# Input groups of three feed-forwards by seven half-sized products, on one Trainium2 core

## The chip, the core and the metric

The program runs on one core of one Trainium2 chip. The metric is the device time of one execution, in microseconds (us). TensorE (PE) multiplies, VectorE (DVE) and ScalarE (ACT) do elementwise work, GpSimd (POOL) some sums, and SyncE (SP) issues the DMAs. Every engine works through its own queue in order and waits on semaphores.

## What is computed

A model of three blocks on x of 512 tokens by 1024, all in float32. The first two (`DEPTH` = 2) are alike: a gated feed-forward, a mixing sublayer (retention and attention), and a second gated feed-forward. The third has a mixing part with a memory and a feed-forward with a squared ReLU. The change is in the feed-forwards:

```python
def swiglu(h, w_in, w_out):
    gu = h @ w_in
    a, b = gu[..., :D_FF], gu[..., D_FF:]
    return (jax.nn.silu(a) * b) @ w_out

for l in range(DEPTH):
    x = x + 0.5 * swiglu(rmsnorm(x, norm_ffn1[l]), w_ffn1_in[l], w_ffn1_out[l])
    h = rmsnorm(x, norm_mix[l])
    x = x + mixing_sublayer(h, w_in[l], b_forget[l], ret_norm[l], w_o_ret[l], w_o_fox[l], w_out[l])
    x = x + 0.5 * swiglu(rmsnorm(x, norm_ffn2[l]), w_ffn2_in[l], w_ffn2_out[l])
```

 `D_FF` is 2816, so `w_in` has 2 x 22 tiles of 128 columns. The third block ends with `x + jnp.square(jax.nn.relu(hm @ w_mlp_in)) @ w_mlp_out`, with 4096 hidden columns.

## The kernel before

**Three passes.** Activations lie transposed in SBUF, 128 features by 512 tokens for a tile. Each operand is kept as two rounded parts, `hi` and `lo`, so that one product of a weight tile and an activation tile is three matmuls of 512 columns into one PSUM bank: hi by hi, lo by hi, hi by lo (L1657).

**Units and groups.** Weights come in units of 128 x 1024 float32 (512 KB). A unit is what PE works on at a time. `unit` (from L1620) of the PE program runs 24 matmuls for one. An input group (`gemm`) computes two output tiles from all 8 input tiles: two units, 48 matmuls, two PSUM banks. The groups of a gated feed-forward alternate: two tiles of the silu half, then the two tiles that they gate. A feed-forward runs in two pieces (`ffn_pieces`), of 12 and of 10 hidden tiles: first all input groups of the piece (12 or 10), then the output groups, which read `hid_hi` and `hid_lo` and add to x.

**The way of a unit.** SP loads it into one of three `raw` buffers. ACT copies it rounded into `w_hi` (L1689), and DVE subtracts for `w_lo` (L2075). There are three `w_hi` and `w_lo` buffers (`SPLIT`), and the split of unit i+2 is in the tail of unit i (`AHEAD`), so it can start when PE has finished unit i-1 and must be done when PE starts unit i+2. PE waits for `lo_split`.

**The way of a result.** A finished group is evicted in the tail of the next unit. `evict_silu`: DVE multiplies the bank with the row scale `rstd_b` into `silu_t` (L2358), ACT applies the silu (L1813). `evict_hidden`: for each of two tiles DVE multiplies with `rstd_b` into `tmp` (L2220) and with `silu_t` (L2231), ACT rounds into `hid_hi` (L1819), and DVE subtracts for `hid_lo` (L2086).

**What sets the order.** A class `Plan` builds a list of beats (one beat per unit) before any instruction is issued. Each beat has a `tail`, a list of items; each engine's program walks the beats and issues its part of every item in that order. `hooks` and `timed` put further items (statistics, spreads, memory tiles) in tails.

The names that the change touches: `HID` (hidden tiles with room), `ffn_pieces`, `feed_forward`, `gemm`, `split_unit` of ACT and DVE, `load_unit` and `load_tables` of SP, and `prepare_memory`.

## Time and profile before

| | us |
|---|---|
| median of three runs | 3125.79 (3125.71 to 3126.05) |
| the profiled execution, span from first to last instruction | 3124.5 |
| PE busy | 3108.5 (99% of the span), 14334 matmuls |
| DVE busy | 1536.1 (49%) |
| ACT busy | 1097.2 (35%) |
| POOL busy | 253.3 (8%) |
| DMA | 97 GB/s on average |

The profiled execution's own time from start to end on the device is not given apart from its span; the span lies 1.3 us under the median of the runs. The page gives for each engine how long it was busy, and for each group of instructions busy time, mean time of one, and the idle time in front of them with what ended it. Matmuls overlap: a matmul of 512 columns is shown with 390 ns, but the next one starts 227 ns after it, so only starts tell what PE spends on one. PE stands at full clock in all 40 slices of the page.

### The profile page before, as it was taken

To read this page: it belongs to the slowest core of one execution; us is meant where nothing else is said; L and a number is where in the kernel's file an instruction comes from. 1 tells how busy PE (TensorE), PEld (TensorE's weight loads), DVE (VectorE), ACT (ScalarE), POOL (GpSimd) and SP (SyncE) were. 2 spreads that over 40 slices of the span, in tenths; PEclk is the share of its full clock that TensorE was granted. 3 is DMA by queue.
4 is the path that set the end of the run, shared out by engine and by line. 5 is a ranking of instruction groups with operands and counts; after the bars stand their busy time and mean duration, and the time that the engine had idled before them with its cause. 6 is when DMAs were issued, how large, how long until landed. Compare 5 with 4: busy or idle time off the path is not lost.

```text
span 3124.5 us, 35882 instructions
## 1 busy us (share of the span) xinstructions
PE 3108.5 (99%) x14334; PEld 2531.9 (81%) x14334; DVE 1536.1 (49%) x2472; ACT 1097.2 (35%) x1536; POOL 253.3 (8%) x223
## 2 busy tenths in 40 slices
PE   9999999999999999999999999999999999999998
PEld 7888887788888888888877788888888877888887
DVE  6434436565443444344456555434556555564352
ACT  5323335333322332233344333322456433332222
POOL 0000104102000010000022011000201000110001
PEclk9999999999999999999999999999999999999999
DMA  5333322222433233333222233233332333333332
GB/s 155 95 96 97 131 88 68 75 81 95 140 96 96 91 105 95 101 95 115 95 75 68 69 105 110 95 95 97 105 107 78 97 96 100 101 95 95 101 94 74
DMA packets 95044, 302.01 MB, mean 97 GB/s; under 512 B 11088, under 2 KB 21456, under 8 KB 94300
## 3 DMA queue, kind: packets, MB, share of 16 engines
q1 hardware_dynamic: 94880, 299.73, 30.8%
q8 instruction: 114, 1.87, 0.2%
q14 instruction: 50, 0.41, 0.0%
HBM read 297.54 MB, written 5.29 MB: 97 GB/s over the span
## 4 chain that ended last, share of the span: by engine, by line
PE 99%; DMA 0%; DVE 0%; ACT 0%; issue 0%; SPq 0%; POOL 0%; POOLq 0%; ACTq 0%; DVEq 0%
PE bank L1657 93%; PE score_ps L1483 1%; PE out_ps L1516 1%; PE turn_ps L1494 1%; PE out_ps L1535 1%; PE score_ps L1525 1%; PE score_ps L1557 1%; PE score_ps L1607 0%; PE turn_ps L1503 0%; PE out_ps L1568 0%; PE turn_ps L1432 0%; PE turn_ps L1414 0%; DMA raw<-w_ffn_in 0%; PE out_ps L1595 0%; PE score_ps L1585 0%; DMA rgw<-rg_in 0%
## 5 line engine op out<-in xcount | busy, mean ns | idle before, releaser
L2075 DVE TENSOR_TENSOR w_lo<-raw,w_hi 128x1024 fp32r<-128x1024 f32 (+1 forms) x548 | 674.5, 1231 | 1188.1 <-ACT w_hi L1689 1187.6
L1657 PE MATMUL bank<-in_hi,w_hi 128*128 128x512 f32 x2704 | 1077.5, 398 | 1.0 <-DVE in_lo L2081 1.0
L1657 PE MATMUL bank<-in_hi,w_lo 128*128 128x512 f32 x2704 | 1054.4, 390 | 0.0
L1657 PE MATMUL bank<-in_lo,w_hi 128*128 128x512 f32 x2704 | 1053.7, 390 | 0.0
L1689 ACT ACTIVATE w_hi<-raw 128x1024 fp32r<-128x1024 f32 (+1 forms) x548 | 567.3, 1037 | 1095.7 <-PE bank L1657 1089.0
L1657 PEld LDWEIGHTS bank<-in_hi,w_hi 128*128 128x128 f32 x2704 | 507.9, 188 | 125.5 <-issue 20.9
L1657 PEld LDWEIGHTS bank<-in_hi,w_lo 128*128 128x128 f32 x2704 | 507.5, 188 | 108.2
L1657 PEld LDWEIGHTS bank<-in_lo,w_hi 128*128 128x128 f32 x2704 | 508.2, 188 | 103.5 <-issue 2.4
L1657 PE MATMUL bank<-hid_hi,w_hi 128*128 128x512 f32 x960 | 373.4, 389 | 0.0
L1657 PE MATMUL bank<-hid_lo,w_hi 128*128 128x512 f32 x960 | 373.4, 389 | 0.0
L1657 PE MATMUL bank<-hid_hi,w_lo 128*128 128x512 f32 x960 | 373.4, 389 | 0.0
L1989 POOL TENSOR_TENSOR ssum<-ssum,tmp 128x512 f32<-128x512 f32 x55 | 77.3, 1406 | 1773.9 <-ACT tmp L1700 1771.1
L1657 PEld LDWEIGHTS bank<-hid_hi,w_hi 128*128 128x128 f32 x960 | 180.2, 188 | 37.4
L1657 PEld LDWEIGHTS bank<-hid_hi,w_lo 128*128 128x128 f32 x960 | 180.2, 188 | 37.4
L1657 PEld LDWEIGHTS bank<-hid_lo,w_hi 128*128 128x128 f32 x960 | 180.2, 188 | 37.3
L1819 ACT ACTIVATE hid_hi<-tmp 128x512 fp32r<-128x512 f32 x120 | 76.0, 634 | 196.4 <-DVE tmp L2231 144.5
L2220 DVE TENSOR_TENSOR tmp<-bank,rstd_b 128x512 f32<-128x512 f32 x204 | 136.1, 683 | 18.0 <-PE bank L1657 15.4
L2086 DVE TENSOR_TENSOR hid_lo<-tmp,hid_hi 128x512 fp32r<-128x512 f32 x120 | 82.6, 689 | 5.9
L1813 ACT ACTIVATE silu_t<-silu_t 128x512 f32<-128x512 f32 x88 | 53.9, 632 | 80.7 <-DVE silu_t L2358 80.7
L1657 PE MATMUL bank<-mrg_hi_t,w_hi 128*128 128x512 f32 x192 | 74.9, 390 | 0.0
L1657 PE MATMUL bank<-mrg_hi_t,w_lo 128*128 128x512 f32 x192 | 74.7, 389 | 0.0
L2241 DVE SCALAR_TENSOR_TENSOR xT<-bank,xT 128x512 f32<-128x512 f32 x104 | 66.8, 683 | 13.2 <-PE bank L1657 13.2
(339 smaller groups left out, 2590.0 us busy)
## 6 DMA issues: line engine op xcount, KB each, us to landing
raw<-w_ffn_in SPq DMA_DIRECT2D x175, 512.0 KB, 3.5
raw<-w_mix SPq DMA_DIRECT2D x90, 512.0 KB, 3.5
raw<-w_ffn_out SPq DMA_DIRECT2D x80, 512.0 KB, 3.5
raw<-w_mixb SPq DMA_DIRECT2D x58, 512.0 KB, 3.6
raw<-w_mlp_in SPq DMA_DIRECT2D x32, 512.0 KB, 3.5
raw<-w_mlp_out SPq DMA_DIRECT2D x32, 512.0 KB, 3.5
raw<-w_w_out SPq DMA_DIRECT2D x16, 512.0 KB, 3.5
raw<-w_ffn_out SPq DMA_DIRECT2D x16, 256.0 KB, 2.7
```

The source lines that it names most:

```text
L1483: mm = pe.matmul(score[k][:, 0:keys], DST["fq"][hp][64 * k:64 * k + 64, i * P:(i + 1) * P], DST["fk"][hp][64 * k:64 * k + 64, 0:keys], sta ...
L1494: mm = pe.transpose(turn_ps[:, b * P:(b + 1) * P], p[:, b * P:(b + 1) * P], ident[:])
L1516: mm = pe.matmul(out_ps[64 * k:64 * k + 64, i * P:(i + 1) * P], fv[:, b, h * FDH:(h + 1) * FDH], pt[:, b * P:(b + 1) * P], start=b == 0, s ...
L1657: mm = pe.matmul(ps, lhs, rhs, start=first and step == 0, stop=last and step == 2, skip_group_check=True)
L1689: act.activation(w_hi[:, i % SPLIT, cut], raw[:, i % RAW, cut], ACT.Copy).then_inc(S_["hi_split"], 1)
L1813: act.activation(b, b, ACT.Silu).then_inc(S_["silu"], 1)
L1819: act.activation(SRC["hid"][0][part["h"]], tmp[part["t"].b], ACT.Copy).then_inc(S_["hid_hi"], 1)
L1989: pool.tensor_tensor(dst, dst, tmp[s["place"].b][:, 0:n], ALU.add).then_inc(S_["ssum_add"], 1)
L2075: dve.tensor_tensor(w_lo[:, i % SPLIT, cut], raw[:, i % RAW, cut], w_hi[:, i % SPLIT, cut].bitcast(F32), ALU.subtract).then_inc(S_["lo_spl ...
L2086: dve.tensor_tensor(SRC[name][1][j], x, SRC[name][0][j].bitcast(F32), ALU.subtract).then_inc(S_[name + "_lo"], 1)
L2220: dve.tensor_tensor(tmp[t.b], product(it, o), RSTD["rstd"], ALU.mult).then_inc(S_["dve_evict"], 1)
L2241: dve.scalar_tensor_tensor(x, product(it, part["o"]), it["scale"], x, ALU.mult, ALU.add).then_inc(S_["dve_evict"], 1)
```

## The change

In three feed-forwards (`ffn2_in0`, `ffn1_in1`, `ffn2_in1`) some input groups are computed by seven products of half size, after Strassen and Winograd. The 2 output tiles, the 8 input tiles (two halves of 4) and the 512 tokens (`LEFT` and `RIGHT`, 256 each) make a 2 x 2 by 2 x 2 block product. Seven products, each of one output tile, 4 input tiles and 256 tokens, are 84 matmuls of 256 columns. Which groups: `by_products`; from group 4 on in the piece of twelve and from group 0 in the piece of ten, three of every four, but not the last two of a piece: 5 and 6 of 22. `ffn1_in0` and `mlp_in` have none.

What it adds:

- **Forms.** Sums and differences of activation blocks, made once per feed-forward (`make_forms`): eight scaled copies on ACT, four sums and four low halves of 1024 columns on DVE, four high halves on ACT, spread over the first ten beats.
- **Weight sums.** Four per group, on DVE, 512 columns each, `t1` to `t4` (`st_sum`), in the raw buffers; the split then takes 3584 columns in six pieces where it took 2048 in two.
- **Four beats per group** where there were two units: beat 1 `left_first`, `left_last`; beat 2 `difference`, `second`; beat 3 `third`; beat 4 `right_last`, `fourth`. Beat 3 of a group is put behind beat 1 of the next one, and beat 4 behind its beat 2. `second`, `third` and `right_last` go on accumulating in the bank of `left_first`, so each waits until ACT has copied the value before it (`m1`, `u2`, `u3`), and `fourth` waits for DVE's combination `c22`.
- **Copies and combinations.** Four copies of 256 columns from PSUM on ACT (`st_copy`), three combinations of 256 columns on DVE (`st_combine`); in the tail of a beat of products they stand before the split, in the tail of a unit behind it. Then the two tiles are finished as one instruction of 1024 columns: `finish_silu` or `finish_hidden`, `hidden_high`, `hidden_low`. A plain hidden group whose silu pair is not finished yet is evicted behind that pair's `finish_silu`.
- **Room.** `HID` falls from 16 to 12, so `mlp_in` and `mlp_out` run in three pieces (12, 10, 10) and not in two of 16. Four more raw buffers; seven PSUM banks while products run. `decay` is loaded for each block and not once, and the memory tiles are prepared in the last output stage, two per hook.

The diff, cut to this:

```diff
-HID = 16
+HID = 12
+QUARTER = UNIT // 2
+LEFT, RIGHT = slice(0, S // 2), slice(S // 2, S)
+FORMS = ("difference", "second", "third", "fourth")
+MORE_RAW = 4
+PLAIN_FIRST = {"ffn1_in0": (12, 10), "ffn2_in0": (4, 0), "ffn1_in1": (4, 0), "ffn2_in1": (4, 0), "mlp_in": (6, 5, 5)}
...
-    half = (n_hidden // 2 + 1) // 2 * 2
-    return [(0, half), (half, n_hidden - half)]
+    n = -(-n_hidden // HID)
+    out, first = [], 0
+    for i in range(n):
+        count = 2 * -(-((n_hidden - first) // 2) // (n - i))
+        out.append((first, count))
+        first += count
+    return out
+def by_products(name, piece, n_groups):
+    return [PLAIN_FIRST[name][piece] <= i < n_groups - 2 and i % 4 != 3 for i in range(n_groups)]
...
+    def product_beat(self, pieces, products):
+        i = self.units()
+        beat = dict(i=i, early=[], slots=[], tail=[], pieces=pieces, products=products, load=None, half=None)
+        self.beats.append(beat)
+        self.inp.through = i + 1
+        self.into = beat["tail"]
+        self.flush()
+        self.item("split_hi", i=i + AHEAD)
+        self.item("split_lo", i=i + AHEAD)
+        beat["split_end"] = len(beat["tail"])
+        if self.hooks:
+            self.hooks.popleft()()
+        for fn in self.timed.pop(i, ()):
+            fn()
+        self.run_later()
+        return beat
+    def run_later(self):
+        todo, self.later = self.later, []
+        for fn in todo:
+            fn()
...
+    def seven_products(self, name, out, finish):
+        if not self.many_banks:
+            self.open_banks()
+        self.groups += 1
+        i = self.units()
+        at = self.cursor.get(name, 0)
+        self.cursor[name] = at + 2 * P * UNIT
+        first, second = [self.load(i, name, at + k * P * UNIT, UNIT, self.stage_start) for k in range(2)]
+        st = dict(first=first, second=second, e0=i, out=out)
+        sums = self.bank_over.take(1)
+        plain = self.bank_over.take(1)
+        self.weight_sums(st, self.beats[-2], "t1", "t2")
+        def product(form, at, bank, start, *waits):
+            return dict(form=form, at=at, bank=bank[0], start=start, waits=waits, st=st,
+                        over=self.bank_over.overs(bank) if start else [], version=self.form_at(form))
+        def piece(at, src, off, ready, n=QUARTER):
+            return dict(at=at, n=n, src=src, off=off, ready=ready)
+        self.product_beat([piece(0, first, 0, None, UNIT)],
+                          [product("left_first", 0, sums, True), product("left_last", QUARTER, plain, True)])
+        def after_first(units=self.units()):
+            self.copy_out(st, "m1", units, sums[0], 0, LEFT)
+            self.combine(st, "c11", units, plain[0], 0, LEFT, "m1", "add")
+            self.bank_over[plain] = ("st_combined", st["c11"])
+        self.waiting.append(after_first)
+        if self.left:
+            self.left.popleft()()
+        self.weight_sums(st, self.beats[-1], "t3", "t4")
+        apart = self.bank_over.take(1)
+        self.product_beat([piece(0, first, 0, "t1"), piece(QUARTER, "t2", 0, "t2")],
+                          [product("difference", 0, apart, True), product("second", QUARTER, sums, False, "m1")])
+        def after_second(units=self.units()):
+            self.copy_out(st, "u2", units, sums[0], 1, LEFT)
+        self.waiting.append(after_second)
+        def third():
+            self.product_beat([piece(0, second, 0, "t3")], [product("third", 0, sums, False, "u2")])
+            def after_third(units=self.units()):
+                self.copy_out(st, "u3", units, sums[0], 1, RIGHT)
+                self.combine(st, "c22", units, apart[0], 1, RIGHT, "u3", "subtract")
+            self.waiting.append(after_third)
+        def fourth():
+            first["last"] = second["last"] = self.units()
+            self.product_beat([piece(0, first, QUARTER, "t4"), piece(QUARTER, second, QUARTER, None)],
+                              [product("right_last", 0, sums, False, "u3"), product("fourth", QUARTER, apart, False, "c22")])
+            def after_fourth(units=self.units()):
+                self.copy_out(st, "c21", units, sums[0], 0, RIGHT)
+                self.bank_over[sums] = ("st_copied", st["c21"])
+                self.combine(st, "c12", units, apart[0], 1, LEFT, "u2", "subtract")
+                self.bank_over[apart] = ("st_combined", st["c12"])
+                self.later.append(lambda: finish(st))
+            self.waiting.append(after_fourth)
+        if self.left:
+            self.left.popleft()()
+        self.left.extend([third, fourth])
...
+        for n, work in enumerate((lambda: values(range(4)), lambda: values(range(4, DT)), lambda: form("difference"),
+                                  lambda: form("second"), lambda: split("difference"), lambda: split("second"),
+                                  lambda: form("third"), lambda: split("third"), lambda: form("fourth"),
+                                  lambda: split("fourth"))):
+            self.after(n + 1, work)
...
+            def finish_silu(st, j, awaiting=awaiting):
+                awaiting.remove(j)
+                st["v"], st["silu"] = self.add("dve_evict"), self.add("silu")
+                self.item("finish_silu", st=st, rstd=self.vals["rstd", "rstd"])
+                self.vals["silu", j] = self.vals["silu", j + 1] = st["silu"]
+            def finish_hidden(st, j, first=first, held=held):
+                h = j - (n_hidden if gated else 0)
+                st["v"], st["gated"] = self.add("dve_evict"), self.add("gated")
+                it = self.item("finish_hidden", st=st, gated=gated, rstd=self.vals["rstd", "rstd"], silu=None)
+                if gated:
+                    it["silu"], it["b"] = self.vals["silu", h], held[h]
+                    held[h].over_at("gated", st["gated"])
+                    held[h + 1].over_at("gated", st["gated"])
+                def high():
+                    st["hi"] = self.add("hid_hi")
+                    self.item("hidden_high", st=st, h=h - first, hid_units=self.hid_open)
+                    self.later.append(low)
+                def low():
+                    st["lo"] = self.add("hid_lo")
+                    self.item("hidden_low", st=st, h=h - first)
+                    self.hid.ready[h - first] = self.hid.ready[h - first + 1] = st["lo"]
+                    for place in st["out"]["places"]:
+                        place.over_at("hid_lo", st["lo"])
+                self.later.append(high)
...
+            groups = swiglu_groups(first, n) if gated else pairs(first, n)
+            seven = by_products(w_in, piece, len(groups))
+            if any(seven) and not made:
+                made = True
+                self.make_forms()
+            for tiles, by_seven in zip(groups, seven):
+                if not by_seven:
+                    self.gemm(w_in, DT, [tiles], self.inp, evict_in, fresh=tiles is groups[0])
+                    continue
+                j = tiles[0]
+                in_silu = gated and j < n_hidden or not gated and (j // 2) % 2
+                ring = "silu" if in_silu else "tmp"
+                places = (self.silu if in_silu else self.tmp).take_pair()
+                out = dict(ring=ring, b=places[0].b, places=places, overs=[p.over for p in places if p.over])
+                if gated and j < n_hidden:
+                    held[j], held[j + 1] = places
+                    awaiting.add(j)
+                    self.seven_products(w_in, out, lambda st, j=j: finish_silu(st, j))
+                else:
+                    self.seven_products(w_in, out, lambda st, j=j: finish_hidden(st, j))
...
+            def products(b):
+                i = b["i"]
+                pe.wait_ge(S_["lo_split"], i + 1)
+                for part in b["products"]:
+                    for name, value in part["over"]:
+                        pe.wait_ge(S_[name], value)
+                    for which in part["waits"]:
+                        pe.wait_ge(S_["st_combined" if which == "c22" else "st_copied"], part["st"][which])
+                    if formed.get("form_lo", 0) < part["version"]:
+                        formed["form_lo"] = part["version"]
+                        pe.wait_ge(S_["form_lo"], part["version"])
+                    ps = bank[part["bank"]][:, 0:S // 2]
+                    for k in range(TT):
+                        hi, lo = moving(part["form"], k)
+                        at = slice(part["at"] + k * P, part["at"] + (k + 1) * P)
+                        wh, wl = w_hi[:, i % SPLIT, at], w_lo[:, i % SPLIT, at]
+                        for step, (x, y) in enumerate(((hi, wh), (lo, wh), (hi, wl))):
+                            mm = pe.matmul(ps, y, x, start=part["start"] and k == 0 and step == 0,
+                                           stop=k == TT - 1 and step == 2, skip_group_check=True)
+                mm.then_inc(S_["unit_used"], 1)
...
+                elif kind == "st_combine":
+                    dve.wait_ge(S_["unit_used"], it["units"])
+                    dve.wait_ge(S_["st_copied"], it["st"][it["copied"]])
+                    dve.tensor_tensor(half_out(it), half_bank(it), half_out(it),
+                                      ALU.add if it["op"] == "add" else ALU.subtract).then_inc(S_["st_combined"], 1)
+                elif kind == "st_sum":
+                    st, which = it["st"], it["which"]
+                    if which == "t1":
+                        dve.wait_ge(S_["lo_split"], st["e0"] + 1)
+                        dve.wait_ge(S_[f"unit_loaded_{st['second']['slot']}"], st["second"]["landed"])
+                    elif which == "t2":
+                        dve.wait_ge(S_["st_sum"], st["t1"])
+                    elif which == "t4":
+                        dve.wait_ge(S_["st_sum"], st["t2"])
+                    dst, x, y = sum_of(st, which)
+                    dve.tensor_tensor(dst, x, y, ALU.add).then_inc(S_["st_sum"], 1)
+                elif kind == "finish_silu":
+                    pair = out_pair(it["st"]["out"])
+                    dve.wait_ge(S_["rstd"], it["rstd"])
+                    dve.wait_ge(S_["st_copied"], it["st"]["c21"])
+                    dve.wait_ge(S_["st_combined"], it["st"]["c12"])
+                    dve.tensor_tensor(pair, pair, rstd_twice, ALU.mult).then_inc(S_["dve_evict"], 1)
+                elif kind == "finish_hidden":
+                    pair = out_pair(it["st"]["out"])
+                    dve.wait_ge(S_["rstd"], it["rstd"])
+                    dve.wait_ge(S_["st_copied"], it["st"]["c21"])
+                    dve.wait_ge(S_["st_combined"], it["st"]["c12"])
+                    dve.tensor_tensor(pair, pair, rstd_twice, ALU.mult).then_inc(S_["dve_evict"], 1)
+                    dve.wait_ge(S_["dve_evict"], it["st"]["v"])
```

Where it moves instructions, three places.

ACT, in `ffn2_in0` before, around the eviction of a hidden group (`w_hi` splits, `silu_t` evict_silu, `hid_hi` evict_hidden):

```order
L1689 ACTIVATE w_hi<-raw 128x1024 [waits unit_used,unit_loaded_0]
L1813 ACTIVATE silu_t<-silu_t 128x512 [waits dve_evict] x2
L1689 ACTIVATE w_hi<-raw 128x1024 [waits unit_used,unit_loaded_1]
L1689 ACTIVATE w_hi<-raw 128x1024 [waits unit_used,unit_loaded_2]
L1819 ACTIVATE hid_hi<-tmp 128x512 [waits unit_used,gated] x2
L1689 ACTIVATE w_hi<-raw 128x1024 [waits unit_used,unit_loaded_0]
```

One eviction stands between two splits, and nothing that PE waits for at once is behind it but the split of two units later.

ACT, in `ffn2_in0` now, at the first group by seven after the plain hidden group (L2183 is `st_copy`, L2187 `finish_silu`, L2176 `evict_hidden`):

```order
L2183 ACTIVATE silu_t<-bank_1 128x256 [waits unit_used]
L2045 ACTIVATE w_hi<-raw_more 128x1024 [waits unit_loaded_5,unit_used]
L2187 ACTIVATE silu_t<-silu_t 128x1024 [waits dve_evict]
L2176 ACTIVATE hid_hi<-tmp 128x512 [waits unit_used,gated] x2
L2183 ACTIVATE silu_t<-score_ps 128x256 [waits gated,unit_used]
L2045 ACTIVATE w_hi<-raw_more 128x512 [waits st_sum,unit_used]
```

The first row is `c21` of the silu pair before; the fifth is `m1` of the new group, for which its product `second` waits, and it stands behind the silu and both `hid_hi`.

DVE, at the same place now (L2459 low splits, L2768 weight sums, L2774 `finish_silu`, L2611 and L2622 `evict_hidden`, L2756 `st_combine`):

```order
L2459 TENSOR_TENSOR w_lo<-raw_more,w_hi 128x1024 [waits hi_split]
L2768 TENSOR_TENSOR raw_more<-raw_more 128x512
L2768 TENSOR_TENSOR raw_more<-raw_more,second_sum 128x512 [waits st_sum]
L2768 TENSOR_TENSOR raw_more<-raw_more 128x512 [waits unit_loaded_6,lo_split]
L2768 TENSOR_TENSOR second_sum<-raw_more 128x512 [waits st_sum]
L2774 TENSOR_TENSOR silu_t<-silu_t,rstd_b 128x1024 [waits st_combined,st_copied,rstd]
L2611 TENSOR_TENSOR tmp<-bank,rstd_b 128x512 [waits hid_lo,unit_used,rstd]
L2622 TENSOR_TENSOR tmp<-tmp,silu_t 128x512 [waits silu,dve_evict]
L2611 TENSOR_TENSOR tmp<-bank,rstd_b 128x512 [waits ssum_add]
L2622 TENSOR_TENSOR tmp<-tmp,silu_t 128x512 [waits silu,dve_evict]
L2477 TENSOR_TENSOR hid_lo<-tmp,hid_hi 128x512 [waits hid_hi] x2
L2756 TENSOR_TENSOR silu_t<-score_ps,silu_t 128x256 [waits st_copied,unit_used]
```

A split, four sums and a scaling of 1024 columns now stand in front of the eviction of the plain group, and the eviction in front of the new group's first combination.

## Rows read from the trace of the kernel before

**Rows 1.** The page: busy time and share of the span; the chain's shares.
```profile
PE 3108.5 (99%) x14334; PEld 2531.9 (81%) x14334; DVE 1536.1 (49%) x2472; ACT 1097.2 (35%) x1536; POOL 253.3 (8%) x223
...
PE 99%; DMA 0%; DVE 0%; ACT 0%; issue 0%; SPq 0%; POOL 0%; POOLq 0%; ACTq 0%; DVEq 0%
```
**Rows 2.** The chain in order of time: start us, us, what.
```profile
783.13 353.65 PE bank L1657 x1560
...
1143.15 353.65 PE bank L1657 x1560
```
**Rows 3.** Who waited for whom: us in total, times, longest us.
```profile
DVE w_lo L2075 <- ACT w_hi L1689: 1187.6, 487, 8.0
ACT w_hi L1689 <- PE bank L1657: 1089.0, 319, 4.9
```
**Rows 4.** Windows: stretch, us, PE PEld DVE ACT POOL busy, PEclk, DMA, GB/s.
```profile
780.00:900.00 120.00, 120.00 (x533) 99.33 (x533) 55.24 (x68) 38.21 (x46) 0.00 (x0) 1.00 0.39 123
```
**Rows 5.** Timeline of PE, memory projection: start us, us, instruction.
```profile
2241.12 0.28 PE L1657 MATMUL bank<-mem_hi_t,w_hi 128*128 128x256 f32 x1
...
2246.87 0.40 PE L1657 MATMUL bank<-in_hi,w_hi 128*128 128x512 f32 x1
```
**Rows 6.** Groups of DVE and ACT by form: busy us, mean ns, idle before.
```profile
L2075 DVE TENSOR_TENSOR w_lo<-raw,w_hi 128x1024 fp32r<-128x1024 f32 x523 | 656.6, 1256 | 1158.5 <-ACT w_hi L1689 1158.0
...
L2445 DVE TENSOR_TENSOR p<-score_ps,decay 128x256 f32<-128x256 f32 x8 | 3.4, 421 | 4.7 <-PE score_ps L1525 4.7
...
L1689 ACT ACTIVATE w_hi<-raw 128x1024 fp32r<-128x1024 f32 x523 | 551.9, 1056 | 1055.8 <-PE bank L1657 1049.1 <-DMA raw<-w_ffn_in 4.8
...
L1689 ACT ACTIVATE w_hi<-raw 128x512 fp32r<-128x512 f32 x25 | 15.7, 628 | 39.9 <-PE bank L1657 39.9
...
L1891 ACT ACTIVATE pt<-turn_ps 128x256 f32<-128x256 f32 x16 | 6.0, 377 | 4.4 <-PE turn_ps L1503 4.4
```
**Rows 7.** Timelines of DVE, then ACT, at a hidden group's eviction.
```profile
833.33 1.23 DVE L2075 TENSOR_TENSOR w_lo<-raw,w_hi 128x1024 fp32r<-128x1024 f32 x1 [4.21 <-ACT w_hi L1689]
834.47 0.68 DVE L2220 TENSOR_TENSOR tmp<-bank,rstd_b 128x512 f32<-128x512 f32 x1
835.19 0.69 DVE L2231 TENSOR_TENSOR tmp<-tmp,silu_t 128x512 f32<-128x512 f32 x1
835.80 0.68 DVE L2220 TENSOR_TENSOR tmp<-bank,rstd_b 128x512 f32<-128x512 f32 x1
...
837.24 0.63 ACT L1819 ACTIVATE hid_hi<-tmp 128x512 fp32r<-128x512 f32 x1 [0.69 <-DVE tmp L2231]
```
**Rows 8.** Timeline of ACT behind the beat that begins at 2241.12.
```profile
2241.38 1.06 ACT L1689 ACTIVATE w_hi<-raw 128x1024 fp32r<-128x1024 f32 x1 [1.66 <-PE bank L1657]
```
**Rows 9.** Windows of PE at the program's end: us, PE busy, PEclk, DMA, GB/s.
```profile
3112.00:3113.00 1.00, 0.00 (x0) 1.00 0.00 0
...
3114.00:3116.00 2.00, 1.41 (x7) 0.50 0.00 0
```
**Rows 10.** Timeline of PE: four identity matmuls and what follows, twice.
```profile
2252.35 0.60 PE L1414 MATMUL turn_ps<-ident,ssum 128*128 128x128 f32 x4
2252.70 0.48 PE L1657 MATMUL bank<-in_hi,w_hi 128*128 128x512 f32 x1
...
3114.59 1.09 PE L1432 MATMUL turn_ps<-ident,col 128*128 128x128 f32 x4 [2.72 <-DVE col L2112]
3115.47 1.06 PE L1432 MATMUL score_ps<-ident,col 128*128 128x128 f32 x4
```
**Rows 11.** Timeline of PE at the program's start.
```profile
1.05 6.31 PE L1669 MATMUL turn_ps<-ones 128*128 128x128 f32 x28 [1.05 <-DVE ones L2524]
...
7.43 0.39 PE L1657 MATMUL bank<-in_lo,w_hi 128*128 128x512 f32 x1
```
**Rows 12.** A memory tile's low half (ns min/median/max); DMA issues (us to landing).
```profile
L2461 DVE SCALAR_TENSOR_TENSOR mem_lo_t<-memx,vec,mem_hi_t x8: 479/960/961, 1916.7 to 1955.7; 128x256 fp32r<-128x256 f32 x8
...
decay<-decay_in SPq DMA_DIRECT2D x1, 1024.0 KB, 4.9
```

More of the change, by code:

```diff
@@ L136, in grow, with __init__, take, overs @@
         self.over += [None] * by
+class Banks:
+    def __init__(self, n):
+        self.free, self.over = deque(range(n)), {}
+    def take(self, n, low=False):
+        if low:
+            self.free = deque(sorted(self.free, key=lambda b: b >= 4))
+        return tuple(self.free.popleft() for _ in range(n))
+    def overs(self, banks):
+        return sorted({self.over[b] for b in banks if b in self.over})
+    def __setitem__(self, banks, over):
+        for b in banks:
+            self.over[b] = over
+            self.free.append(b)
 class Source:
@@ L272, in gemm, with load, place_loads @@
             self.waiting.append(finish)
+    def load(self, i, name, at, cols, more=0):
+        self.loads.append(dict(beat=i, name=name, at=at, cols=cols, last=None, more=more))
+        return self.loads[-1]
+    def place_loads(self):
+        slots = [dict(over=None, last=b - RAW, uses=0) for b in range(RAW + MORE_RAW)]
+        for ld in self.loads:
+            if ld["more"]:
+                for s in slots[RAW:]:
+                    if s["last"] < ld["more"] - 1:
+                        s["over"], s["last"] = ("unit_used", ld["more"]), ld["more"] - 1
+            b = min(range(RAW + MORE_RAW if ld["more"] else RAW), key=lambda k: slots[k]["last"])
+            s = slots[b]
+            assert s["last"] < ld["beat"]
+            s["uses"] += 1
+            ld.update(slot=b, over=s["over"], landed=16 * s["uses"])
+            s["over"], s["last"] = ("lo_split", ld["last"] + 1), ld["last"]
@@ L1119, in build @@
         self.n_units = self.units()
+        self.place_loads()
         return self
@@ L2572, in starts, with in_pieces @@
     return [[first_col + t * P for t in g] for g in groups]
+def in_pieces(name, groups):
+    out = []
+    for piece, g in enumerate(groups):
+        out.append((0, DT, [tuple(c) if seven else c for c, seven in zip(starts(0, g), by_products(name, piece, len(g)))]))
+    return out
 def plans():
```

306 lines of the change are left out of this document (241 added, 65 removed).

## The prediction

> **What bounds the kernel now.** I read the engine shares and the chain that ended last first: TensorE (PE) is busy 99% of the span and is 99% of the chain [rows 1]. The chain in order of time then shows that no feed-forward stage contains a gap: one piece runs 353.65 us with 1560 matmuls of 512 columns, 226.7 ns from start to start, and the next stage has another like it [rows 2]. So only two things can change the time: the array time that is issued, and new gaps between matmuls. The waits say how far the other engines are from being late: ScalarE (ACT) waits 1089.0 us for PE to free a split buffer, VectorE (DVE) waits 1187.6 us for ACT [rows 3]. In 120 us of a feed-forward DVE is busy 55 us and ACT 38 [rows 4]. Their spare time is large as a sum; what the change needs from them, though, is speed at single points, so I also read how they answer one group, instruction by instruction [rows 7].
>
> **What the products save.** A group of two output tiles is 48 matmuls of 512 columns; by seven products it is 7 x 12 = 84 of 256. The trace has 256-column matmuls with the same three passes in the memory projection: 48 of them, each with its own weight load, start between 2241.12 and 2246.87, which is 119.8, say 120 ns each [rows 5]. A group costs 48 x 226.7 = 10.88 us before and 84 x 120 = 10.08 us after: 0.80 us saved. Of 22 groups 11 change (5 in the piece of twelve, 6 in the piece of ten), in three feed-forwards: 33 groups, **-26.4 us**. The saving is 7% and not 12% because both widths carry the same 13 ns over one column per cycle at 2.4 GHz (213.3 and 106.7 ns). The Trainium skill (TensorE: Matmul & The Clock Gate, "Back-to-back issue gap") gives N/2.4 + 2.5 ns for one matmul; by that the groups would be 10.36 and 9.17 us and the saving 39 us. The rows here show the larger cost at both widths, so they stand.
>
> **What the engines get to do.** DVE starts the next instruction 0.09 us before the last one's end: 1.14 us for 1024 columns, 0.60 for 512 [rows 7], and 0.33 for 256 out of PSUM (0.42 less 0.09) [rows 6]. Per group by seven: splitting 3584 columns in six pieces 4.14, four weight sums 2.4, three combinations 1.0, then 1.14 (silu) or 3.42 (hidden), so 8.7 or 11.0 us; a plain hidden group takes 6.0. Silu, hidden, silu by seven and one plain hidden: 8.7 + 11.0 + 8.7 + 6.0 = 34.4 us of 3 x 10.08 + 10.88 = 41.1. DVE is 84% busy and not the bound, but both queues are in order, and a beat is now 2.88 or 1.44 us where it was 5.44. ACT's answer to the end of a beat starts 0.26 us after it [rows 5, 8]; a 256-column copy takes it 0.38, a 512 or 1024 split 0.63 or 1.06 [rows 6]. I walked these queues with those numbers.
>
> **Place 1, the beat after a plain group; twice per feed-forward.** The order of the change shows the queue: ACT has, in front of the copy of the first product ("m1"), the silu of the pair before the last, then both `hid_hi` of the plain hidden group; DVE has split, four sums, a 1024-wide scaling and only then that group's eviction. Count from the start of beat 1 of the group: ACT splits until 1.7; DVE 1.7 to 2.85 the low half, four sums to 5.35, scaling to 6.6; ACT silu 6.6 to 7.7; DVE's first product with silu 7.7 to 8.4, second pair's scaling and product to 9.7; ACT second `hid_hi` to 10.35, m1 to 10.7. PE runs beat 1 (2.88) and `difference` (1.44) and then stands before `second`, which accumulates in the bank that m1 reads, from 4.3 to 10.7: **6.4 us**. Before, this chain (scaling 834.47 to second `hid_hi` 837.87, 3.4 us) ran inside a 5.44 us unit with nobody waiting [rows 7]. Six places: +38.4 us.
>
> **Place 2, a silu pair finished between two groups by seven; three per feed-forward.** In beat 1 DVE must end the low split of beat 2 (3.2 us, since ACT begins its high half only at 0.6) before it scales the pair (4.3); ACT's silu ends at 5.4, m1 at 5.8, the high split of beat 4 at 7.0, its low split at 8.3. Beat 4 was due at 7.2. **1.1 us** each, nine times: +9.9.
>
> **Place 3, the first group by seven of the piece of twelve; once per feed-forward.** The forms' last sums and splits (1.23 us on DVE, 1.06 on ACT each) share the queues with the eviction of the plain group: m1 0.7 us late, the split of beat 3 and the copy before it 1.7, the next beat 1.1. **3.5 us** each: +10.5.
>
> **The clock.** At the end of the program PE stood still for 2.72 us, and the granted clock went from 1.00 to 0.50, that is from 2.4 to 1.2 GHz [rows 9, 10]. A gap of 6.4 us after place 1 should do the same. The price at the low level: four identity matmuls start 0.88 us before the next instruction at 0.50, and 0.35 us before it at full clock [rows 10], so I take twice 120 ns for the half products. What follows a return to work no row shows. From below the price is nothing; from above it is half of the 6.31 us of matmuls that stand at the program's start before matmuls of 0.39 us, the full pace, follow [rows 11], 3.2 us. I take the middle, 1.6: 6 x 1.6 = +9.6. The Trainium skill (TensorE: Matmul & The Clock Gate, "What's actually happening") has the clock halved after an idle stretch and restored only after a busy one, which speaks against any change that opens long gaps; with that rule the sum is 3168, without it 3158.
>
> **At nothing.** The feed-forwards' 33 x 2 weight loads keep their bytes; `decay` is loaded once more (4.9 us, on SP behind a wait, with four units of loads ahead of it) [rows 12]. Form values and first forms lie in plain units where DVE idles over half. The memory tiles move from eight units of the input stage to four of the last output stage: two in a unit of 2.7 or 5.4 us, each 0.96 us on DVE [rows 12] and about as much on ACT. The last feed-forward has three pieces instead of two: the same 1536 matmuls and four more evictions of two tiles, each as long on DVE as two scalings in rows 7, under 1.4 us. If any of these covers failed, the next late thing would be a low split, at 1 us or so: I allow -1 to +6 us.
>
> **Sum.** 3125.8 - 26.4 + 38.4 + 9.9 + 10.5 + 9.6 = 3167.8, forecast **3168 us**. The profiled execution has a span of 3124.5; the median 3125.79 is 1.3 above it, and I carry that unchanged.
>
> **Rivals.**
> - *Array time wins, on the other side: faster.* If the place-1 wait is not there (the sums and the scaling of the pair finished a beat earlier than I walk, so m1 is out in time), only places 2 and 3 remain: 3125.8 - 26.4 + 20.4 = 3120. For it: DVE is idle half of the time now [rows 4] and the change puts copies first in beats of products. Against it: in this beat m1 stands in the tail of beat 2, behind the tail of beat 1 with the eviction. It decides at 1.0 us per place: six waits under that keep the sum below 3125.8. Chance 0.12, with values down to 3099 when nothing waits.
> - *The clock does not fall, or comes back at once:* 3158. The gap contains 6.4 us of a silent PE, over twice the 2.72 us at the end, so I give it 0.18.
> - *DVE becomes the bound.* If its overlap of 0.09 us is lost wherever it waits, and some instructions run as the slow ones of the trace do (the 1024 split has a mean of 1256 ns [rows 6] against the 1.23 us of the walk), the four groups cost about 40 us of 41.1 and the queue has no slack to catch up in: some 1.5 us more in each of the 11 stretches of three groups by seven, 3168 + 17, 3185. Chance 0.12.
> - *The change does not issue fewer columns.* It does by its order: 84 rows of 256 columns in a group. No chance given.
> - *Forecast:* 0.56; 0.02 that it all cancels.
>
> **How the numbers follow.** A change under 0.2% (6 us) can't be told from none here. Faster takes the first rival: 0.12; the same: 0.02; slower the rest, 0.86. The range must reach both slower rivals: its low end is 3158 less 1.5 us less at each of six places and a few us in places 2 and 3, 3142; its high end 3168 plus the full bound of the clock (+9.6) plus the allowance and a part of the DVE case, 3188. Left out are the first rival and a few per cent above.
>
> **What would show it.** Right: 256-column matmuls 120 ns apart, 2772 of them; PE idle of some 50 to 65 us, six waits near 6 us that end on ACT's PSUM copy, and the granted clock at 0.50 behind them; ACT waiting for DVE's `tmp` product in front of them. Step by step wrong: a spacing above 130 ns takes the whole saving; no wait over 3 us for a copy means place 1 was mis-walked; clock at 1.00 in all slices means no clock cost; DVE over 90% in the product stretches and waits on low splits everywhere mean the third rival. The prediction as a whole is wrong if the time is below 3142.

## The result, and the profile after

| | before | after |
|---|---|---|
| median of four runs each | 3125.89 (3125.71 to 3126.05) | 3168.46 (3167.89 to 3168.89) |
| span of the profiled execution | 3124.5 | 3167.1 |
| mean granted clock of PE | 0.998 | 0.992 |

The ratio is 1.0136, with a 95% interval of 1.0122 to 1.015: the change makes the kernel 42.6 us slower, although PE works off fewer columns. The page after, engine shares and then the shares of the chain, against [rows 1]:

```profile
PE 3100.6 (98%) x15522; PEld 2579.8 (81%) x15522; DVE 1743.5 (55%) x2815; ACT 1213.1 (38%) x1808; POOL 252.8 (8%) x223
...
PE 94%; DVE 2%; ACT 2%; issue 2%; DMA 0%; SPq 0%; POOL 0%; POOLq 0%; ACTq 0%; DVEq 0%
```

PE has 1188 more matmuls, 33 groups times 36 (84 instead of 48). DVE has 207 us more to do and ACT 116. The chain that was 99% PE now leaves it for 6% of the span. The averages tell nothing of where: no engine but PE is busy over 55%. The waits of PE do (engine, line, in brackets what it waited for: us in total, times, longest us):

```profile
PE score_ps L2003 <- ACT silu_t L2183: 37.1, 6, 6.2
PE bank L2003 <- DVE w_lo L2459: 9.5, 12, 1.5
...
PE score_ps L2003 <- DVE w_lo L2459: 1.5, 3, 0.5
PE bank L2003 <- ACT silu_t L2183: 1.4, 3, 0.5
```

L2003 is the matmul of a half-sized product, L2183 ACT's copy out of PSUM, L2459 the low half of a split. Six waits of 6.2 us for a copy make three quarters of what the half-sized products wait. This is one of them on PE (start us, us, instruction, in brackets the idle time and its releaser):

```profile
860.13 0.28 PE L2003 MATMUL bank<-form_hi_t,w_lo 128*128 128x256 f32 x1
866.59 0.58 PE L2003 MATMUL score_ps<-form_hi_t,w_hi 128*128 128x256 f32 x1 [6.18 <-ACT silu_t L2183]
866.97 0.42 PE L2003 MATMUL score_ps<-form_lo_t,w_hi 128*128 128x256 f32 x1
867.18 0.41 PE L2003 MATMUL score_ps<-form_hi_t,w_lo 128*128 128x256 f32 x1
```

From start to start it is 6.46 us where it should be 0.12, so the array loses 6.34. And here is what stood in the way, first ACT's queue, then DVE's, at the same time:

```profile
862.42 1.06 ACT L2187 ACTIVATE silu_t<-silu_t 128x1024 f32<-128x1024 f32 x1 [4.96 <-DVE silu_t L2774]
864.31 0.63 ACT L2176 ACTIVATE hid_hi<-tmp 128x512 fp32r<-128x512 f32 x1 [0.83 <-DVE tmp L2622]
865.63 0.63 ACT L2176 ACTIVATE hid_hi<-tmp 128x512 fp32r<-128x512 f32 x1 [0.69 <-DVE tmp L2622]
866.17 0.37 ACT L2183 ACTIVATE silu_t<-score_ps 128x256 f32<-128x256 f32 x1
```

```profile
857.50 1.23 DVE L2459 TENSOR_TENSOR w_lo<-raw_more,w_hi 128x1024 fp32r<-128x1024 f32 x1 [0.49 <-ACT w_hi L2045]
858.64 0.69 DVE L2768 TENSOR_TENSOR raw_more<-raw_more 128x512 f32<-128x512 f32 x1
...
861.17 1.22 DVE L2774 TENSOR_TENSOR silu_t<-silu_t,rstd_b 128x1024 f32<-128x1024 f32 x1
862.31 0.68 DVE L2611 TENSOR_TENSOR tmp<-bank,rstd_b 128x512 f32<-128x512 f32 x1
863.58 0.69 DVE L2622 TENSOR_TENSOR tmp<-tmp,silu_t 128x512 f32<-128x512 f32 x1 [0.59 <-ACT silu_t L2187]
...
864.91 0.69 DVE L2622 TENSOR_TENSOR tmp<-tmp,silu_t 128x512 f32<-128x512 f32 x1
```

The last row of ACT is the copy m1 that `second` waits for. It takes 0.37 us. It may start when beat 1 has ended, and that was 1.44 us before PE stopped at 860.25, so at 858.8. It stands behind a silu and two high halves that nobody on PE needs soon, and these wait for DVE, which has a split, four sums and a scaling first (the first `...` stands for the other three sums). ACT was idle for 6.48 us (4.96, 0.83 and 0.69) of the 8.7 before m1: a queue can be mostly idle and late.

What each of the shorter waits costs, start to start in `ffn2_in0` (the other two feed-forwards repeat it): at place 3 (the first group by seven of the piece of twelve) 0.63, 1.65 and 0.82 us, at place 2 (a silu pair finished between two groups by seven) 0.67 us three times.

The clock, in windows of PE (stretch, us, PE busy, granted clock, DMA share, GB/s):

```profile
860.50:863.50 3.00, 0.00 (x0) 1.00 0.00 0
864.00:870.00 6.00, 3.41 (x16) 0.50 0.00 1
870.50:871.50 1.00, 1.00 (x11) 1.00 0.00 0
```

In the middle of the gap it falls from 1.00 to 0.50, from 2.4 to 1.2 GHz, and the first 17 matmuls behind the gap still run at 0.50, 0.213 us from start to start and not 0.12. Added up, the starts at 0.50 come 1.8 and 1.6 us late at the two such places of this feed-forward and 2.7, 2.1, 1.9 and 1.7 at those of the other two, 11.7 us in all. The Trainium skill (TensorE: Matmul & The Clock Gate, "What's actually happening") says that an idle array is put to 1.2 GHz and that only work brings back 2.4. The trace agrees at these six gaps.

### The profile page after: what moved, and what is told of

It reads as the page before. It is cut to its first block, busy times and chain, and to the rows that moved or that the text cites. A ratio compares the mean times of both kernels' runs of the same rounds, so it can differ in the third digit from the quotient of the medians.

```text
span 3167.1 us, 39210 instructions
## 1 busy us (share of the span) xinstructions
PE 3100.6 (98%) x15522; PEld 2579.8 (81%) x15522; DVE 1743.5 (55%) x2815; ACT 1213.1 (38%) x1808; POOL 252.8 (8%) x223
## 4 chain that ended last, share of the span: by engine, by line
PE 94%; DVE 2%; ACT 2%; issue 2%; DMA 0%; SPq 0%; POOL 0%; POOLq 0%; ACTq 0%; DVEq 0%
PE bank L1974 78%; PE bank L2003 4%; PE score_ps L2003 2%; PE score_ps L1974 2%; PE out_ps L1974 1%; ACT w_hi L2045 1%; PE out_ps L2003 1%; PE score_ps L1801 1%; PE out_ps L1834 1%; DVE w_lo L2459 1%; PE turn_ps L1812 1%; DVE silu_t L2774 1%; PE score_ps L1843 1%; PE out_ps L1853 1%; DVE raw_more L2768 1%
## 5 line engine op out<-in xcount | busy, mean ns | idle before, releaser
L1974 PE MATMUL bank<-in_hi,w_hi 128*128 128x512 f32 x2056 | 825.3, 401 | 1.7 <-DVE in_lo L2472 1.7
L1974 PE MATMUL bank<-in_hi,w_lo 128*128 128x512 f32 x2056 | 802.3, 390 | 0.0
L1974 PE MATMUL bank<-in_lo,w_hi 128*128 128x512 f32 x2056 | 801.9, 390 | 0.0
L1974 PEld LDWEIGHTS bank<-in_hi,w_hi 128*128 128x128 f32 x2056 | 386.3, 188 | 100.0 <-issue 22.2
L1974 PEld LDWEIGHTS bank<-in_hi,w_lo 128*128 128x128 f32 x2056 | 385.9, 188 | 82.8
L1974 PEld LDWEIGHTS bank<-in_lo,w_hi 128*128 128x128 f32 x2056 | 386.7, 188 | 77.8 <-issue 2.4
L1974 PEld LDWEIGHTS bank<-hid_hi,w_lo 128*128 128x128 f32 x960 | 180.2, 188 | 37.1
L2459 DVE TENSOR_TENSOR w_lo<-raw_more,w_hi 128x512 fp32r<-128x512 f32 (+1 forms) x120 | 93.4, 795 | 74.7 <-ACT w_hi L2045 74.4
L2611 DVE TENSOR_TENSOR tmp<-bank,rstd_b 128x512 f32<-128x512 f32 x171 | 113.6, 684 | 23.5 <-PE bank L1974 15.5
L2176 ACT ACTIVATE hid_hi<-tmp 128x512 fp32r<-128x512 f32 x96 | 60.8, 633 | 148.9 <-DVE tmp L2622 96.1
L2003 PE MATMUL bank<-form_hi_t,w_hi 128*128 128x256 f32 x312 | 89.7, 287 | 7.8 <-DVE w_lo L2459 6.4
L2003 PE MATMUL bank<-form_lo_t,w_hi 128*128 128x256 f32 x312 | 88.2, 283 | 0.0
L2003 PE MATMUL bank<-form_hi_t,w_lo 128*128 128x256 f32 x312 | 88.2, 283 | 0.0
```

The lines of the kernel that those rows point to most:

```text
L1974: mm = pe.matmul(ps, lhs, rhs, start=first and step == 0, stop=last and step == 2, skip_group_check=True)
L2003: mm = pe.matmul(ps, y, x, start=part["start"] and k == 0 and step == 0, stop=k == TT - 1 and step == 2, skip_group_check=True)
L2176: act.activation(SRC["hid"][0][part["h"]], tmp[part["t"].b], ACT.Copy).then_inc(S_["hid_hi"], 1)
L2459: lo = dve.tensor_tensor(w_lo[:, i % SPLIT, to], source(part), w_hi[:, i % SPLIT, to].bitcast(F32), ALU.subtract)
L2611: dve.tensor_tensor(tmp[t.b], product(it, o), RSTD["rstd"], ALU.mult).then_inc(S_["dve_evict"], 1)
```

## The experiments

Medians in us. The kernel before, run beside each of them, had 3125.8 to 3126.1; the change has 3168.5. All edits are made to the changed kernel, and the diffs show their main lines.

**What does the room cost?** The change without one group by seven, and so without forms; the three pieces, the loads of `decay` and the place of the memory tiles stay as they are.

```diff
-PLAIN_FIRST = {"ffn1_in0": (12, 10), "ffn2_in0": (4, 0), "ffn1_in1": (4, 0), "ffn2_in1": (4, 0), "mlp_in": (6, 5, 5)}
+PLAIN_FIRST = {"ffn1_in0": (12, 10), "ffn2_in0": (12, 10), "ffn1_in1": (12, 10), "ffn2_in1": (12, 10), "mlp_in": (6, 5, 5)}
```

> All groups plain again, with the rest of the change kept (12 hidden tiles of room, three pieces in the last feed-forward, seven raw buffers laid out, decay loaded per block, memory tiles late). My theory, that products and the queues around them carry the whole +42.6 us: 3123 to 3130 us, no gap over 0.4 us in the feed-forwards. Rival, that part of the loss is the room (more pieces, later memory): 3131 to 3145.

Measured 3126.5 (ratio 1.0002, 0.9993 to 1.0011). The prediction's "at nothing" holds: all of the 42 us hang on the groups by seven.

**What does the clock cost?** The gap at place 1 is filled with matmuls into a spare bank; they wait for nothing and their result is not read (`restart` marks beat 2 of a group that follows a finished silu pair and a plain eviction).

```diff
+                    if part["form"] == "second" and b["restart"]:
+                        for d in range(40):
+                            hi, _ = moving(part["form"], d % TT)
+                            pe.matmul(turn_ps[:, 0:S // 2], w_hi[:, i % SPLIT, 0:P], hi, start=True, stop=True,
+                                      skip_group_check=True)
```

> Before the product second of the first group after a plain one, 40 half-sized matmuls into an unused PSUM bank, 4.8 us of array time inside the 6.4 us wait; nothing else moves. Clock theory: the wait for ACT's copy shrinks to about 1.5 us after the last dummy, the granted clock stays at 1.00 behind it, and the six places give back 1.6 to 2 us each: 3156 to 3160. Rival, that the clock costs nothing here: unchanged, 3167 to 3169.

Measured 3159.5 (3158.9 to 3160.7), 8.9 us less, 1.5 per gap. The gap from start to start is the same 6.46 us; PE does 4.96 us of useless work in it, and behind it runs at full clock:

```profile
859.57 4.96 PE L1999 MATMUL turn_ps<-form_hi_t,w_hi 128*128 128x256 f32 x40
865.91 0.39 PE L2012 MATMUL score_ps<-form_hi_t,w_hi 128*128 128x256 f32 x1 [1.38 <-ACT silu_t L2192]
866.13 0.28 PE L2012 MATMUL score_ps<-form_lo_t,w_hi 128*128 128x256 f32 x1
```

```profile
862.00:866.00 4.00, 2.62 (x23) 2.42 (x21) 3.28 (x6) 2.48 (x5) 0.00 (x0) 1.00 0.00 0
```

The granted clock is 1.00 behind all six gaps. So the 11.7 us of late starts are gone, and 8.9 arrive: this run has two waits of PE for a DVE combination that the change doesn't have, at 1009.9 and 1991.4, and they take 1.0 and 1.2 us from start to start. What causes them was not tested.

**Place 1 alone.** The eviction of the plain group is put off by two beats and made in three steps, and ACT's silu of the finished pair comes two beats later, so that the copies stand in front of both.

```diff
                 if outs[0][0] - n_hidden in awaiting:
-                    self.later.append(lambda: evict_in(outs, units, pair))
+                    if self.beats[-1]["products"]:
+                        self.deferred = "staged"
+                        self.later.append(lambda: self.later.append(lambda: self.later.append(
+                            lambda: evict_in(outs, units, pair, stages=True))))
...
                     return
...
+                if stages:
+                    def highs():
+                        self.item("plain_high", parts=parts, hid_units=hid_units)
+                        self.later.append(lambda: self.item("plain_low", parts=parts))
+                    self.later.append(highs)
...
+                if self.deferred == 'staged':
+                    self.later.append(lambda: self.later.append(act_part))
+                else:
+                    act_part()
```

> Only at the beat after a plain group: ACT's silu of the finished pair two tails later, the plain hidden group's eviction two tails later and in three steps (DVE products, ACT halves, DVE low halves), so that m1 is not behind them. Queue-order theory: six waits of 6.3 us and the clock's share go, 3168.5 - 38 - 11 = 3119.5, with up to 1 us left per place: 3118 to 3126. Rival, that DVE's amount of work is the bound: the waits come back as waits for low splits, 3140 to 3165.

Measured 3124.6. In this form the plain group takes its two places in the ring `tmp` late too, and what the kernel computes is wrong; a place that another pair still uses would explain that, but no run shows it. So the edit was run again with the places taken where the change takes them (`own = [self.tmp.take() for _ in outs]` at the deferral):

> Only place 1 is altered: the plain group's products are taken on DVE two beats later, its high halves on ACT one beat after that, its low halves on DVE one more, and ACT's silu of the finished pair two beats later; the places in the temporary ring are taken where they were. Theory (the copy of m1 stands behind the silu and both high halves in ACT's queue, and the idle array then costs clock): 38.0 us of wait and 8.9 us of clock go, so 3119 to 3126. Rival (DVE has too much work in these stretches and the wait comes back a beat or two later): above 3150.

Measured 3124.0 (3123.3 to 3124.8), 44.5 us less than the change. Its six waits of 6.2 us are gone from the profile; what is left is:

```profile
PE bank L2027 <- DVE w_lo L2483: 10.0, 12, 1.5
...
PE score_ps L2027 <- ACT silu_t L2207: 2.4, 3, 0.8
...
PE score_ps L2027 <- DVE w_lo L2483: 1.5, 3, 0.5
PE bank L2027 <- ACT silu_t L2207: 1.4, 3, 0.5
```

Taking away 38.0 us of gap and the 8.9 us of the filled gaps would be 46.9, with the 11.7 us of the trace 49.7. Some of it came back, most as three new waits for a copy, `silu_t` L2207, of 0.8 us and 0.95 from start to start. No work was removed, only moved; so this part of the slowdown is the order in two queues.

**Place 2 alone.** ACT's silu of a pair that is finished between two groups by seven comes two beats later (`if not self.deferred: self.later.append(lambda: self.later.append(act_part))`).

> Only place 2 is altered: ACT's silu of a pair finished between two groups by seven comes two beats later. Theory (ACT's silu ahead of the next copy is the whole wait): nine waits of 0.67 us go, 3168.5 - 6.0 = 3162.5, range 3161 to 3165. Rival (DVE's product of the finished pair, not ACT's silu, is what the next copy stands behind): no change, 3167 to 3169.5.

Measured 3161.6 (3161.3 to 3162.6): 6.8 less, the nine waits of 0.67 us (6.0) and a little.

**Place 3 alone.** The last plain hidden group in front of the first by seven is evicted in the same three steps, and the forms are made sooner. The condition in the first added line is the one that matters below:

```diff
+                stages = stages or bool(gated and self.beats[-1]["products"])
...
-                                  lambda: form("second"), lambda: split("difference"), lambda: split("second"),
-                                  lambda: form("third"), lambda: split("third"), lambda: form("fourth"),
+                                  lambda: [form("second"), form("third")], lambda: split("difference"),
+                                  lambda: [split("second"), split("third")], lambda: form("fourth"),
```

> Only place 3 is altered: the plain hidden group in front of the first group by seven is evicted in three beats instead of one, and the forms are made one beat earlier. Theory (DVE's queue at the start of a piece of twelve is too full for one beat, and has room in the next): three times 3.1 us go, 3168.5 - 9.3 = 3159.2, range 3157 to 3162. Rival (DVE is behind in total there, so the wait only moves to a later beat): 3165 to 3169.

Measured 3141.8 (3141.1 to 3143.5): 26.6 less and not 9.3. A miss, and both theories missed. The waits say why: those of place 3 are gone (three times 1.5 and 0.65 us for a low split and 0.5 for a copy), but those of place 1 have shrunk as well.

```profile
PE score_ps L2022 <- ACT silu_t L2202: 20.3, 6, 3.4
PE bank L2022 <- DVE w_lo L2478: 3.1, 6, 0.5
```

The three steps were written for every plain hidden group that is evicted behind a beat of products, and that of place 1 is one too. ACT's rows at that place, now at 859:

```profile
859.40 1.06 ACT L2206 ACTIVATE silu_t<-silu_t 128x1024 f32<-128x1024 f32 x1 [4.96 <-DVE silu_t L2799]
860.37 0.36 ACT L2202 ACTIVATE silu_t<-score_ps 128x256 f32<-128x256 f32 x1
860.63 0.62 ACT L2064 ACTIVATE w_hi<-raw_more 128x512 fp32r<-128x512 f32 x1
861.29 0.63 ACT L2195 ACTIVATE hid_hi<-tmp 128x512 fp32r<-128x512 f32 x1
```

The mistake splits place 1: the two `hid_hi` in front of m1 are worth 2.8 of the 6.3 us, the silu with what DVE does ahead of it the other 3.5. The same run shows the clock at 0.50 behind such a gap of 3.5 us too, here just behind it:

```profile
1012.50:1016.00 3.50, 0.19 (x2) 1.00 0.00 0
1016.50:1019.50 3.00, 3.00 (x16) 0.50 0.00 0
1020.00:1021.00 1.00, 1.00 (x11) 1.00 0.00 0
```

But not behind every one. At its third gap, in `ffn1_in1`, the clock stays at 1.00:

```profile
1223.00:1226.00 3.00, 0.05 (x1) 1.00 0.00 0
1226.50:1229.00 2.50, 2.50 (x21) 1.00 0.01 3
```

The starts at 0.50 behind the other five come 2.5, 1.4, 2.6, 1.4 and 1.4 us late, behind this one none: 9.3 us, against 11.7 behind the six gaps of 6.3. To have place 3 by itself, the condition was narrowed to groups that no finished pair precedes (`and not any(it["kind"] == "finish_silu" for it in self.beats[-1]["tail"])`):

> As the run of place 3, but the plain groups at place 1 are evicted in one piece as in the change (in that run their high and low halves had moved one beat later as well, and its waits at place 1 were 3.4 us each instead of 6.2). Theory: only the 3.1 us of place 3 go, three times, so 3168.5 - 9.3 = 3159, range 3157 to 3162; the other 17 us of that run were place 1's. Rival (the forms and the eviction of the first plain group were worth more, through starts of matmuls that no wait shows): 3145 to 3155.

Measured 3158.8 (3158.2 to 3159.6): 9.7 less, as the first theory has it. In its profile place 1 is back at 37.1 us in six waits.

**All three.**

> place1, plus the late ACT silu wherever a silu pair is finished between two groups by seven, plus forms made two beats earlier and the staged eviction at the first group by seven. Queue-order theory: another 3 x (3 x 0.67 + 3.1) = 15 us less than place1, 3103 to 3111, faster than the kernel before. Rival, DVE's amount of work: not below 3125.

Measured 3102.7, with the late ring places, and so the wrong result, of the first run of place 1. With the places taken early:

> Places 1, 2 and 3 together, with the ring places as above. Theory (the three places are independent and everything else is covered): 3168.5 less 38.0 and 8.9 (place 1), 6.0 (place 2), 9.3 (place 3) = 3106, range 3100 to 3110, faster than the kernel before by 0.5 to 0.8%. Rival (waits that the large one hid show up): 3115 to 3126.

Measured 3102.9 (3102.5 to 3104.2), ratio to before 0.9926 (0.9913 to 0.994): 0.7% faster than before, and 65.6 us faster than the change. No half-sized product waits for a copy or a split any more, and the chain is PE again:

```profile
PE 99%; DMA 0%; DVE 0%; ACT 0%; issue 0%; SPq 0%; POOL 0%; POOLq 0%; DVEq 0%; ACTq 0%
```

Of the 26.4 us of array time 23.2 arrive. The trace shows where the rest is. At 21 products the second matmul starts 0.1 us late, 2.1 us in all, with no idle time shown. Before 15 of them a low split or a combination of DVE ended 0.06 us ahead of the product's first matmul, as one does at a shown wait (837.54 and 837.60 in the change), so these look like waits met only just. In front of plain matmuls there is some 1 us more than before, most of it in a wait for `in_lo` of 1.5 us where the longest was 0.6. What causes either was not tested.

**Was the plain group a relief for DVE, or the trouble?** Between the ends every group by seven, three more in each feed-forward, so place 1 can't occur:

```diff
-    return [PLAIN_FIRST[name][piece] <= i < n_groups - 2 and i % 4 != 3 for i in range(n_groups)]
+    return [PLAIN_FIRST[name][piece] <= i < n_groups - 2 for i in range(n_groups)]
```

> The condition that leaves every fourth group plain is dropped, so between the ends every group goes by seven (14 of 22 in each of three feed-forwards), and no plain group stands between two by seven. Theory (place 1 is made by the plain group in between; DVE has just enough room, an estimated 19.3 us of work in 20.2 us of a pair of groups, from 34.4 us in the stretch of three and one less 6.6 us of a plain group): 38.0 and 8.9 us go, about ten more groups save 0.8 us each, a few more waits as at place 2 come, so 3108 to 3125. Rival (DVE's total work is the limit and the plain group was its relief): DVE above 97% busy in these stretches, waits of PE on it in every group, 3140 or more.

Measured 3130.2 (3129.5 to 3131.0), ratio to before 1.0014. The place-1 gaps and the low clock are gone, but the time is 5 us above my range: of the 15 pairs finished between two groups nine now cost 1.8 us (0.96 for the copy and 0.83 for the next split), where I had reckoned with 0.67. Alone, this run can't say whether DVE is full or only in the wrong order. So the edits of places 2 and 3 were put on it:

> As the run without plain groups between, with the edits of places 2 and 3 as well. Theory (waits at places 2 and 3 are a matter of the queues' order): 10 to 18 us under that run, 3095 to 3110. Rival (DVE is full, so that work put later only delays what follows): within 4 us of that run or above it.

Measured 3094.2 (3093.9 to 3094.5), ratio to before 0.9898 (0.9882 to 0.9915): 36.0 less, and the best version here, 1.0% faster than the kernel before. My range for the gain (10 to 18 us) reached only half of it, for the same reason; and of the second matmuls that start 0.1 us late there are 67, 6.9 us in all, in the first of these two runs and 5 in the second. Windows of 40 us in the second piece of `ffn2_in0` of both kernels (stretch, us, busy PE, PEld, DVE, ACT, POOL, granted clock, DMA share, GB/s), first without the two edits:

```profile
992.50:1032.50 40.00, 37.06 (x299) 36.03 (x298) 35.71 (x54) 21.63 (x40) 0.00 (x0) 1.00 0.19 66
```

and with them:

```profile
992.50:1032.50 40.00, 40.00 (x335) 39.96 (x334) 39.66 (x60) 23.64 (x44) 0.00 (x0) 1.00 0.21 76
```

With DVE 89% busy PE stands still for 3 us of 40; with DVE 99% busy it does not stand at all. DVE's amount of work is not the limit in either. It is very near, though: 0.34 us of the 40 are left.

## Why the prediction was right

3168 was forecast and 3168.5 measured. Each term has a run that removes it; those of place 2, place 3 and the clock were taken out one at a time, and place 1 together with its clock. The first kernel that shows the array time is the one with all three places mended:

| step | forecast | start to start in the trace | by experiment |
|---|---|---|---|
| array time | -26.4 | 2772 x 0.12 less 1584 x 0.2267 = -26.5 | -23.2 (all three places mended) |
| place 1 | +38.4 | 6 x 6.34 = +38.0 | with the clock 44.5 |
| place 2 | +9.9 | 9 x 0.67 = +6.0 | 6.8 |
| place 3 | +10.5 | 3 x 3.1 = +9.3 | 9.7 |
| clock | +9.6 | +11.7 (1.6 to 2.7 each) | 8.9, with 2.2 of new waits |
| at nothing | -1 to +6 | | +0.7 (room), within the interval |

- **Array time** was right by its size in the array: half products stand 0.12 us apart, as in [rows 5]. The 39 us by what the Trainium skill (TensorE: Matmul & The Clock Gate, "Back-to-back issue gap") gives for an isolated matmul are not borne out: by it, as an estimate, matmuls of 256 columns would stand 0.109 us apart, and these stand 0.120. After the mending of all waits 3 us less than my term arrive.
- **Place 1** was walked instruction by instruction, and the trace follows it. Counted from the start of beat 1 (855.93, that is 4.3 us before PE stops), the walk had DVE's low half at 1.7, the scaling of the pair at 5.35, ACT's silu at 6.6 and the end of m1 at 10.7; measured are 1.6, 5.2, 6.5 and 10.6. The durations and the overlap of 0.09 us of [rows 6, 7] and the answer of 0.26 us of [rows 8] carried over from stages that looked quite different.
- **Place 2** was too high by 0.4 us each, because the walk fell behind step by step. Counted from the start of beat 1 (829.73) it had the end of DVE's scaling at 4.3, of ACT's silu at 5.4, of m1 at 5.8 and of beat 4's low split at 8.3; measured are 4.1, 5.2, 5.5 and 7.8. Beat 4 was due at 7.2.
- **Place 3** was right in its three parts (0.7, 1.7, 1.1 against 0.63, 1.65, 0.82).
- **The clock** fell as the forecast had it. It cost 1.5 us each by the filled gaps and 2.0 by the trace, and I had taken 1.6. That is luck: 1.6 was the middle between bounds of 0 and 3.2, and no row spoke for the middle.
- **The rivals.** *Array time wins* (3120) is what the kernel with place 1 mended does: 3124. Its mechanism was sound and its condition false. *The clock does not fall* (3158) is the filled gap's 3159.5. *DVE becomes the bound* is not what happens: in the change DVE is 75% busy in the 35.6 us of products before the first gap (824.5 to 860.1), and in the last pair of runs PE waits less where DVE is busier.
- The terms add up to 3167.8 with errors of opposite sign. By the trace places 1, 2 and 3 were 5.5 us too high together and the clock 2.1 too low. What the sum didn't have is some 4 us of late starts: the terms as measured, -26.5 + 38.0 + 6.0 + 9.3 + 11.7, make 38.5 of the 42.6 us. That the agreement is 0.5 us is luck; it is better than the working. The gain of all three edits fits these terms: 38.0 + 6.0 + 9.3 + 11.7 = 65.0 of the 65.6 us measured. Alone the three edits give 44.5 + 6.8 + 9.7 = 61.0, because the one of place 1 brings new waits that the others take away.

The question behind it, where the expected gain went: into a wait that PE had never had. A group in two units needs nothing from ACT in its middle. A group by seven accumulates on in a bank that must be copied out first, four times, so it needs an answer from ACT within a beat of 1.44 to 2.88 us, and ACT takes things in order.

## What to carry to other kernels

When an edit makes the busiest engine depend on a short answer from another, that answer has to stand first in its queue; look at what is in front of it, and at what that waits for in turn, before counting what the edit saves. Here the copy of 0.37 us stood behind work that could come two beats later, and moving that work brought the kernel back to the time of before. The same at two smaller places made it 0.7% faster, with the same instructions. And a busy share says little of lateness either way: ACT was idle most of the time in front of the late copy, and DVE at 99% held nobody up.

## What the runs showed of the hardware

- Where the clock falls, a gap of 3.5 us costs about as much of it as one of 6.3: half products start 0.21 us apart behind both, and 1.4 to 2.6 us are lost behind the one, 1.6 to 2.7 behind the other. But behind one of the six gaps of 3.5 us it stayed at 1.00, and it fell at all six of 6.3. So halving a long wait gives back the wait and little of the clock.
- Forty matmuls whose result nobody reads, issued into a wait, are worth 1.5 us each time, since the array works at 2.4 GHz behind them. Removing the wait was worth five times as much here (44.5 us against 8.9).
- DVE kept a pace of 39.66 us busy in 40 over 60 instructions with PE undisturbed. I had taken 84% for comfortable and expected trouble in the nineties.
